# Order of the first loads and of the context's norm in a two-block transformer kernel

## The chip, the cores and the metric

One core of a Trainium2 chip runs the whole kernel. The metric is device time in microseconds (us) of one execution. Before the change three runs gave 2905.84 to 2907.74 us, median 2906.84.

## The reference, cut to what matters

Two transformer blocks follow each other on 512 tokens of width 1024, with 256 context tokens. Only the start of the first block is touched. It computes, in float32:

```python
sh1, sc1, ... = silu(c) @ w_mod + b_mod          # c: one condition vector, w_mod: 1024 x 6144
cm            = silu(c_ctx) @ w_mod[:, :2048] + b_mod[:2048]
hc = rmsnorm(ctx, norm_mix_pre) * (1 + cm[1]) + cm[0]     # 256 context tokens
hx = rmsnorm(x, norm_mix_pre) * (1 + sc1) + sh1           # 512 tokens
features of hc and hx: matmuls with w_in (gdn keys, values, queries, gates, retention keys, values)
```

Behind it come a depthwise convolution, a chunked retention and a delta rule, a mixture of 64 experts, and a second block with neighbourhood attention and 16 larger experts. None of their code is changed.

## The kernel before, in words

The kernel is a list of stages. Each stage gives one function for each engine (`pe`, `dve_`, `act`, `pool`, `sp`); each engine runs the stages' functions one behind the other, so the order of the work on an engine is the order in the code, written out by hand. Engines wait for one another through counted semaphores: `up` names a step that is counted when it is done, `at` gives the count to wait for.

**first_rows (from line 376)** loads and normalises. SP issues, in this order, the condition vector (line 398), tiles 0 and 1 of x, all of the constants (line 400: 3083 columns, the identity in the first 128), the second block's condition vector, and pieces 0, 2, 4, 6 of the modulation weights (line 403; a piece is 128 rows of w_mod by 2048 columns, 1 MB). ScalarE issues tiles 2 and 3 of x (line 406), the two context tiles (line 407), the biases and gain in column form (`modcol`, line 408) and pieces 1, 3, 5, 7 (line 410). The four tiles of x and two of ctx are numbered 0 to 5. For each, ScalarE squares and sums a row (line 418) and takes the root (line 420), VectorE takes the reciprocal (line 444) and scales the tile (line 448), TensorE turns it by eight transposes against the identity (line 483) into two PSUM banks, and ScalarE (line 433) and VectorE (line 437) each copy one half to `HT`, the transposed tokens, whose columns 0 to 511 are x and 512 to 767 are ctx. TensorE starts this only when the constants have come.

Behind the six tiles TensorE multiplies the two condition vectors with the eight pieces, in order k = 0 to 7, four matmuls each (line 490), into rows of bank 0. ScalarE and VectorE copy the four rows to SBUF (lines 427 and 455), tiny matmuls turn them into columns (line 499), VectorE adds biases and forms scales (lines 459 and 462), and then modulates `HT` in place (line 469): eight instructions for the columns of x, `tokens, 0, k`, and eight for those of ctx, `tokens, 1, k`.

**projections (from line 505)** has groups of eight accumulating matmuls. SP issues three small loads (lines 549 to 551) and, at line 555, the 2 MB chunks of w_in; the first two need no wait, the next ones wait for the end of the chunk two before. Group 0 (line 582) takes the first 128 outputs of chunk 1 over the 512 columns of x, and needs chunk 1 and `tokens, 0, k` for each k; group 1 takes the same outputs over the 256 columns of ctx and waits for `tokens, 1, 7`. The groups go on in such pairs. ScalarE (line 593) and VectorE (line 598) evict them, and they, like POOL with its padding (line 639), wait for `tokens, 1, 7` before they begin.

Of the kernel before, what the change touches and what calls it, by code (L numbers as in the profile page):

```python
# [8 lines left out]
ALU = mybir.AluOpType  # L9
# [85 lines left out]
NCONST = CONSTS.shape[1]  # L95
# [280 lines left out]
def first_rows(K):  # L376

    S, C, I, ps, msb, HT = K.S, K.C, K.I, K.ps, K.msb, K.HT
    rows_at = K.area(K.R0, K.R0 + 4096)
    hb, trash = [rows_at(1024) for _ in range(3)], rows_at(1024)  # L380
    low, high = K.area(K.keep1, K.keep1 + 17716), K.area(K.keep1 + 27708)
    cx = high(2048).rearrange("p (t d) -> p t d", t=2)
    ring = [low(2048) for _ in range(7)] + [high(2048)]
    ss, modcol, mods, scales = K.tiny(6), K.tiny(24), K.tiny(32), K.tiny(16)
    came_w = [S.dma(f"modw{k}") for k in range(8)]
    came_c, came_c2, came_b, came_const = S.dma("cvec"), S.dma("cvec2"), S.dma("modb"), S.dma("consts")
    came_t = [S.dma("x"), S.dma("gains"), S.dma("cx")]
    mm, dve, act_ = S("first_mm"), S("first_dve"), S("first_act")
    tiles = [K.X[:, i, :] for i in range(4)] + [cx[:, i, :] for i in range(2)]
    K.first = dve  # L390
    x_rows = I["x"].rearrange("(t p) d -> p t d", p=128)
    pairs = lambda ap: ap.rearrange("p (n o) -> p n o", o=2)

    def bank(i, half):
        return ps[2 + (2 * i + half) % 6]

    def sp(e):
        e.dma_start(K.scT[0], I["cT"]).then_inc(*came_c.up())
        e.dma_start(K.X[:, 0:2, :], x_rows[:, 0:2, :]).then_inc(*came_t[0].up("x", 0))
        e.dma_start(K.CT, I["consts"]).then_inc(*came_const.up())  # L400
        e.dma_start(K.scT[1], I["cT_2"]).then_inc(*came_c2.up())
        for k in range(0, 8, 2):
            e.dma_start(ring[k], I["w_mod"][0, k]).then_inc(*came_w[k].up())

    def act(e):
        e.dma_start(K.X[:, 2:4, :], x_rows[:, 2:4, :]).then_inc(*came_t[1].up("x", 1))
        e.dma_start(cx, I["ctx"].rearrange("(t p) d -> p t d", p=128)).then_inc(*came_t[2].up("x", 2))
        e.dma_start(modcol, I["modcol"]).then_inc(*came_b.up("first"))
        for k in range(1, 8, 2):
            e.dma_start(ring[k], I["w_mod"][0, k]).then_inc(*came_w[k].up())  # L410
        e.wait_ge(*came_c.at())
        e.activation(K.scT[0], K.scT[0], ACT.Silu).then_inc(*act_.up("silu", 0))
        e.wait_ge(*dve.at("eps"))
        for i in range(6):
            r = ss[:, i:i + 1]
            e.wait_ge(*came_t[i // 2].at("x", i // 2))
            e.wait_ge(*act_.now())
            e.activation(trash, tiles[i], ACT.Square, accum_out=r).then_inc(*act_.up("sq", i))
            e.wait_ge(*act_.at("sq", i))
            e.activation(r, r, ACT.Sqrt, bias=K.eps, scale=1.0 / 1024).then_inc(*act_.up("rms", i))  # L420
            if i:
                out_act(e, i - 1)
        out_act(e, 5)
        e.wait_ge(*mm.at("rows"))
        for g in (2, 3):
            r = slice(32 * g, 32 * g + 2)
            e.activation(msb[r, 0, :], ps[0][r, :], ACT.Copy).then_inc(*act_.up("row", g))
        e.wait_ge(*came_c2.at())
        e.activation(K.scT[1], K.scT[1], ACT.Silu).then_inc(*act_.up("silu", 1))

    def out_act(e, i):
        e.wait_ge(*mm.at("T", i, 0))
        e.activation(HT[:, 0:4, i * 128:i * 128 + 128], heads(bank(i, 0)[:, :]), ACT.Copy).then_inc(*act_.up("out", i))

    def out_dve(e, i):
        e.wait_ge(*mm.at("T", i, 1))
        e.tensor_copy(HT[:, 4:8, i * 128:i * 128 + 128], heads(bank(i, 1)[:, :])).then_inc(*dve.up("out", i))

    def dve_(e):
        e.memset(K.eps, EPS).then_inc(*dve.up("eps"))  # L440
        for i in range(6):
            r = ss[:, i:i + 1]
            e.wait_ge(*act_.at("rms", i))
            e.reciprocal(r, r).then_inc(*dve.up("rms", i))
            e.wait_ge(*dve.at("rms", i))
            if i >= 3:
                e.wait_ge(*mm.at("T", i - 3, 1))
            e.tensor_scalar(hb[i % 3], tiles[i], r, None, ALU.mult).then_inc(*dve.up("scaled", i))
            if i:
                out_dve(e, i - 1)  # L450
        out_dve(e, 5)
        e.wait_ge(*mm.at("rows"))
        for g in (0, 1):
            r = slice(32 * g, 32 * g + 2)
            e.tensor_copy(msb[r, 0, :], ps[0][r, :]).then_inc(*dve.up("row", g))
        e.wait_ge(*came_b.at("first"))
        e.wait_ge(*mm.at("columns"))
        for g in range(4):
            e.tensor_tensor(pairs(mods[:, 8 * g:8 * g + 8]), pairs(ps[1 + g][:, 0:8]), per_row(modcol[:, 4 * g:4 * g + 4], 4, 2),
                            ALU.add).then_inc(*dve.up("mods", g))  # L460
        e.wait_ge(*dve.at("mods", 3))
        e.scalar_tensor_tensor(out=pairs(scales), in0=pairs(mods[:, 16:32]), scalar=1.0, in1=per_row(modcol[:, 16:24], 8, 2),
                               op0=ALU.add, op1=ALU.mult).then_inc(*dve.up("scales"))
        e.wait_ge(*dve.at("scales"))
        e.wait_ge(*act_.at("out", 5))
        for c, cols in enumerate((slice(0, 512), slice(512, 768))):
            for k in range(8):
                at = 2 * k + c
                e.tensor_scalar(HT[:, k, cols], HT[:, k, cols], scales[:, at:at + 1], mods[:, at:at + 1],  # L469
                                ALU.mult, ALU.add).then_inc(*dve.up("tokens", c, k))  # L470

    def pool(e):
        e.wait_ge(*dve.at("scales"))

    def pe(e):
        e.wait_ge(*came_const.at())
        for i in range(6):
            e.wait_ge(*dve.at("scaled", i))
            for half in range(2):
                if i >= 3:  # L480
                    e.wait_ge(*(dve if half else act_).at("out", i - 3))
                for q in range(4):
                    x = e.transpose(bank(i, half)[:, hs(q)], hb[i % 3][:, hs(half * 4 + q)], K.ident)
                x.then_inc(*mm.up("T", i, half))
        e.wait_ge(*act_.at("silu", 0))
        for k in range(8):
            e.wait_ge(*came_w[k].at())
            quarters = ring[k].rearrange("p (f g y) -> p g f y", f=2, g=4)
            for g in range(4):
                x = e.matmul(ps[0][32 * g:32 * g + 2, :].rearrange("p (f y) -> p f y", f=2), K.scT[0][:, k, :],  # L490
                             quarters[:, g], start=(k == 0), stop=(k == 7), skip_group_check=True)
        x.then_inc(*mm.up("rows"))
        for g in range(4):
            r = slice(32 * g, 32 * g + 2)
            e.wait_ge(*(dve if g < 2 else act_).at("row", g))
            if g:
                e.wait_ge(*(dve if g == 2 else act_).at("out", 3 + g // 3))
            for q in range(4):
                x = e.matmul(ps[1 + g][:, 2 * q:2 * q + 2], msb[r, 0, hs(q)], K.ident[r, 32 * g:32 * g + 2], start=True, stop=True)
        x.then_inc(*mm.up("columns"))  # L500

    return pe, dve_, act, pool, sp


def projections(K):
# [51 lines left out]
    def pe(e):  # L557
        for i, (kind, ci, dst, where, _) in enumerate(groups):
            if i == 1:
                e.wait_ge(*K.first.at("tokens", 1, 7))  # L560
            if i == of(ci)[0]:
                e.wait_ge(*(came_w[ci % 2].at(ci) if ci else came_ab.at()))
            if i >= 8:
# [35 lines left out]

    def act(e):  # L600
        e.wait_ge(*K.first.at("tokens", 1, 7))
        for i, g in enumerate(groups):
            if g[1] == 4 and i == of(4)[0]:
                for b in range(12):
# [5 lines left out]

    def dve_(e):
        e.wait_ge(*K.first.at("tokens", 1, 7))
        for i, g in enumerate(groups):
            if g[1] < 4 and g[4] == "V":
                take_dve(e, i)
# [19 lines left out]

    def pool(e):
        e.wait_ge(*K.first.at("tokens", 1, 7))
        for n, c in enumerate((0, 513, 514, 771)):
            e.memset(FM[:, :, c:c + 1], 0.0).then_inc(*pool_.up("pad", n))
        e.wait_ge(*act_.at("out", of(4)[-1]))  # L640
        K.rope_k.pool(e)
# [3083 lines left out]
```

## Time and profile before

| | |
|---|---|
| median of 3 runs | 2906.84 us |
| the profiled execution's own time | 2897.68 us |
| its span in the trace | 2896.0 us |
| TensorE busy | 2550.2 us, 88% of the span |
| VectorE, ScalarE, POOL busy | 868.8, 434.8, 462.1 us |
| mean granted TensorE clock | 0.966 of full |
| HBM read and written | 769.63 and 39.94 MB |

The profile is of one execution. Busy time of an engine is the time in which it had an instruction running; the chain that ended last is followed back from the last instruction, at each step to what released it. Times in a timeline count from the start of the span, which is 1.68 us shorter than that execution's time. A float32 matmul of the kernel shows in the trace as two instructions; a transpose shows as one. `PEclk` is the granted clock of TensorE: 1.00 is 2.4 GHz and 0.50 is 1.2 GHz.

### The profile page before, as it was taken

What the parts mean: (1) busy time and instruction counts of PE and PEld (TensorE: products, weight loads), DVE (VectorE), ACT (ScalarE), POOL (GpSimd) and SP (SyncE); (2) the same over time, 40 slices, a digit from 0 to 9 for tenths busy, and PEclk for the clock granted to TensorE, in tenths of its full rate; (3) what the DMA queues carried; (4) which work ended last, traced back from release to release, by engine and by line L of the source; (5) the groups of instructions that cost most, each with busy time, mean ns of one, the idle gap of its engine ahead of it and who ended that gap; (6) DMA issues with size and microseconds to landing.
All of it is one profiled execution on the core that took longest, in us unless ns stands there. A gap on an engine that the chain in (4) does not pass through costs nothing.

```text
span 2896.0 us, 35205 instructions
## 1 busy us (share of the span) xinstructions
PE 2550.2 (88%) x14664; PEld 1226.6 (42%) x14664; DVE 868.8 (30%) x1539; ACT 434.8 (15%) x940; POOL 462.1 (16%) x374
## 2 busy tenths in 40 slices
PE   6999788899999898889898799959988888888896
PEld 3545556644445444444444345533332223322232
DVE  2045467630235411111111388540211121111212
ACT  2024233210031111111111303410000000000001
POOL 0002444330010343333434101010000000000000
PEclk9999999999999999999999999979999999999999
DMA  5110565342124799999999522359999999999997
GB/s 242 58 58 1 181 223 173 112 167 87 58 91 174 290 379 392 366 346 365 371 392 372 190 109 90 147 196 398 425 425 427 426 426 426 425 427 425 426 427 299
DMA packets 107829, 797.50 MB, mean 275 GB/s; under 512 B 19346, under 2 KB 19778, under 8 KB 56216
## 3 DMA queue, kind: packets, MB, share of 16 engines
q1 hardware_dynamic: 83144, 747.20, 63.2%
q0 software_dynamic: 22688, 39.64, 5.6%
q10 hardware_dynamic: 1840, 8.40, 0.7%
q8 instruction: 118, 1.93, 0.3%
q14 instruction: 39, 0.32, 0.0%
HBM read 769.63 MB, written 39.94 MB: 280 GB/s over the span
## 4 chain that ended last, share of the span: by engine, by line
PE 55%; DMA 30%; DVE 10%; issue 3%; ACT 1%; POOL 1%; SPq 0%; POOLq 0%; ACTq 0%; DVEq 0%
DMA arena<-in_w_down 15%; PE b L3420 8%; DMA yd<-arena 7%; PE b L1641 6%; PE b L2122 5%; PE b L582 4%; PE b L3435 3%; DVE arena L2904 3%; PE b L584 3%; PE b L3460 3%; DMA arena<-in_w_gu 2%; PE b L2140 2%; DMA arena<-h2d,arena 2%; DMA arena<-in_w_mod 2%; PE b L1708 2%
## 5 line engine op out<-in xcount | busy, mean ns | idle before, releaser
L3420 PE MATMUL b<-arena 128*64 128x512 f32 x2048 | 453.1, 600 | 20.2 <-DMA arena<-in_w_up 9.6
L2122 PE MATMUL b<-arena 128*64 128x256 f32 (+1 forms) x3072 | 316.3, 387 | 12.7 <-DMA arena<-in_w_gu 11.3
L3420 PEld LDWEIGHTS b<-arena 128*64 128x64 f32 x2048 | 156.1, 137 | 313.6 <-issue 278.8
L3435 PE MATMUL b<-arena 128*64 128x512 f32 x1024 | 232.2, 597 | 64.1 <-DMA arena<-in_w_down 54.0
L2122 PEld LDWEIGHTS b<-arena 128*64 128x64 f32 (+1 forms) x3072 | 185.7, 131 | 116.8 <-DMA arena<-in_w_gu 13.3
L2481 POOL DMA_INDIRECT yd<-arena x96 | 151.3, 1576 | 317.2 <-ACT arena L2224 145.0
L2140 PE MATMUL b<-arena 128*64 128x512 f32 (+1 forms) x768 | 169.9, 623 | 0.7 <-issue 0.7
L2431 DVE TENSOR_TENSOR arena<-arena,b 128x128 f32<-128x128 f32 x84 | 24.2, 288 | 486.7 <-ACT arena L2217 460.4
L3435 PEld LDWEIGHTS b<-arena 128*64 128x64 f32 x1024 | 72.0, 135 | 223.2 <-issue 115.0
L3558 DVE TENSOR_TENSOR arena<-arena,b 128x512 f32<-128x512 f32 x32 | 20.6, 684 | 470.4 <-PE b L3420 470.4
L1641 PE MATMUL b<-arena 128*128 128x512 f32 x370 | 159.3, 591 | 0.8 <-DVE arena L1451 0.8
L3589 POOL DMA_INDIRECT arena<-h2d,arena x8 | 7.6, 954 | 707.5 <-PE b L3405 678.4
L3460 PE MATMUL b<-arena 64*128 64x512 f32 x256 | 103.4, 687 | 16.1 <-DVE arena L3544 15.2
L3474 ACT ACTIVATE arena<-b 128x512 f32<-128x512 f32 x32 | 17.4, 596 | 648.0 <-PE b L3420 648.0
L582 PE MATMUL b<-arena 128*128 128x512 f32 (+1 forms) x320 | 112.6, 513 | 1.4 <-DVE arena L469 1.4
L2833 PE MATMUL b<-arena 128*128 128x512 f32 x256 | 110.8, 593 | 0.9 <-ACT arena L286 0.9
L1641 PEld LDWEIGHTS b<-arena 128*128 128x128 f32 x370 | 69.8, 189 | 89.7 <-issue 88.7
L2224 ACT ACTIVATE arena<-b,arena 128x512 f32<-128x512 f32 x84 | 57.9, 689 | 304.6 <-DMA yd<-arena 190.8
L2188 PE MATMUL b<-arena 128*128 128x128 f32 x336 | 57.5, 296 | 51.0 <-DMA arena<-h2d,arena 50.8
L2452 POOL DMA_INDIRECT arena<-h2d,arena x84 | 89.9, 1070 | 41.2 <-issue 24.4
L3544 DVE TENSOR_TENSOR arena<-arena,b 128x512 f32<-128x512 f32 x128 | 82.5, 685 | 43.5 <-PE b L3460 43.3
L2904 DVE SCALAR_TENSOR_TENSOR arena<-arena 128x512 f32<-128x512 f32 x120 | 90.3, 752 | 4.1
(528 smaller groups left out, 2965.4 us busy)
## 6 DMA issues: line engine op xcount, KB each, us to landing
arena<-in_w_gu SPq DMA_DIRECT2D x65, 2048.0 KB, 8.8
arena<-in_w_down SPq DMA_DIRECT2D x54, 2048.0 KB, 34.1
arena<-in_w_gate SPq DMA_DIRECT2D x48, 2048.0 KB, 38.1
arena<-in_w_up SPq DMA_DIRECT2D x47, 2048.0 KB, 38.8
arena<-in_w_dn SPq DMA_DIRECT2D x65, 1024.0 KB, 10.7
arena<-in_w_mod SPq DMA_DIRECT2D x80, 512.0 KB, 5.3
arena<-in_w_in SPq DMA_DIRECT2D x18, 2048.0 KB, 8.9
arena<-in_w_up SPq DMA_DIRECT2D x34, 1024.0 KB, 36.4
```

The lines of the kernel that those rows point to most:

```text
L582: x = e.matmul(p[:, 0:n], w[:, k, hs(f)], HT[:, k, lo:lo + n], start=(k == 0), stop=(k == 7))
L584: x = e.matmul(p[:, :], HT[:, k, hs(where)], w[:, k, :], start=(k == 0), stop=(k == 7))
L1641: x = e.matmul(p[:, :], HT[:, k, hs(t)], w[:, at:at + 512], start=(k == 0), stop=(k == 7))
L2122: x = e.matmul(ps[i % 2][to:to + rows, 0:256], XGT[i % 2][:, k % 4, at:at + rows], GUB[place_of(w)][:, k, j * 256:(j + 1) * 256], start=(k ...
L2140: x = e.matmul(ps[4 + q % 2][to:to + rows, :], HDT[q % 2][:, at:at + rows], DNB[place_of(w)][:, j, c * 512:(c + 1) * 512], start=(j == 0), ...
L2452: e.indirect_dma_start(XG[i % 6], None, K.h2d2, off(GI.bitcast(U32)[:, b:b + 1]), bounds_check=1023, oob_is_err=False).then_inc(*came_xg[i ...
L2481: e.indirect_dma_start(K.yd[n % 3], off(to.bitcast(U32)), Y[i % 4], None, bounds_check=1023, oob_is_err=False, compute_op=ALU.add).then_in ...
L2833: x = e.matmul(p[:, :], w[:, k, hs(where)], HT[:, k, 0:512], start=(k == 0), stop=(k == 7))
L2904: e.scalar_tensor_tensor(out=CY[:, b, :], in0=VC[:, b, k:k + 512], scalar=cw[:, b, k:k + 1], in1=CY[:, b, :], op0=ALU.mult, op1=ALU.add).t ...
L3420: x = e.matmul(ps[b + c][64 * hf:64 * hf + 64, :], XS[:, kb, (n % 2) * 64:(n % 2) * 64 + 64], w[kb % 2][:, u * 512:u * 512 + 512], start=( ...
L3435: x = e.matmul(p[64 * hf:64 * hf + 64, :], H[:, c * 4 + j, hi * 64:hi * 64 + 64], w[i // 2][:, (i % 2) * 1024 + hf * 512:(i % 2) * 1024 + ...
L3460: e.matmul(back_to[n, t, hf][:, :], ST[n % 2][r, hs(t)], Y2[n % 2][r, :], start=True, stop=True).then_inc(*mm.up("back", n, t, hf))
```

## The change

SP loads only the identity (128 columns, 64 KB) at the old place of the constants, and the other 2955 columns behind its pieces of the modulation weights, under a semaphore `wout0` that a later stage uses too. ScalarE issues the load of ctx behind its pieces. The norm, transposes and copies of the two context tiles leave the loop of the first six: ScalarE squares them behind its row copies; VectorE scales them behind the modulation of x and modulates them when they have been turned and copied; TensorE turns them between group 0 and group 1 of the projections. The engines wait once for the rest of the constants at the start of the projections' work (TensorE ahead of group 1).

```diff
--- before.py
+++ after.py
@@ -384,6 +384,7 @@
     ss, modcol, mods, scales = K.tiny(6), K.tiny(24), K.tiny(32), K.tiny(16)
     came_w = [S.dma(f"modw{k}") for k in range(8)]
     came_c, came_c2, came_b, came_const = S.dma("cvec"), S.dma("cvec2"), S.dma("modb"), S.dma("consts")
+    came_rest = S.dma("wout0")
     came_t = [S.dma("x"), S.dma("gains"), S.dma("cx")]
     mm, dve, act_ = S("first_mm"), S("first_dve"), S("first_act")
     tiles = [K.X[:, i, :] for i in range(4)] + [cx[:, i, :] for i in range(2)]
@@ -397,36 +398,44 @@
     def sp(e):
         e.dma_start(K.scT[0], I["cT"]).then_inc(*came_c.up())
         e.dma_start(K.X[:, 0:2, :], x_rows[:, 0:2, :]).then_inc(*came_t[0].up("x", 0))
-        e.dma_start(K.CT, I["consts"]).then_inc(*came_const.up())
+        e.dma_start(K.CT[:, 0:128], I["consts"][:, 0:128]).then_inc(*came_const.up())
         e.dma_start(K.scT[1], I["cT_2"]).then_inc(*came_c2.up())
         for k in range(0, 8, 2):
             e.dma_start(ring[k], I["w_mod"][0, k]).then_inc(*came_w[k].up())
+        e.dma_start(K.CT[:, 128:NCONST], I["consts"][:, 128:NCONST]).then_inc(*came_rest.up("consts"))
 
     def act(e):
         e.dma_start(K.X[:, 2:4, :], x_rows[:, 2:4, :]).then_inc(*came_t[1].up("x", 1))
-        e.dma_start(cx, I["ctx"].rearrange("(t p) d -> p t d", p=128)).then_inc(*came_t[2].up("x", 2))
         e.dma_start(modcol, I["modcol"]).then_inc(*came_b.up("first"))
         for k in range(1, 8, 2):
             e.dma_start(ring[k], I["w_mod"][0, k]).then_inc(*came_w[k].up())
+        e.dma_start(cx, I["ctx"].rearrange("(t p) d -> p t d", p=128)).then_inc(*came_t[2].up("x", 2))
         e.wait_ge(*came_c.at())
         e.activation(K.scT[0], K.scT[0], ACT.Silu).then_inc(*act_.up("silu", 0))
         e.wait_ge(*dve.at("eps"))
-        for i in range(6):
-            r = ss[:, i:i + 1]
-            e.wait_ge(*came_t[i // 2].at("x", i // 2))
-            e.wait_ge(*act_.now())
-            e.activation(trash, tiles[i], ACT.Square, accum_out=r).then_inc(*act_.up("sq", i))
-            e.wait_ge(*act_.at("sq", i))
-            e.activation(r, r, ACT.Sqrt, bias=K.eps, scale=1.0 / 1024).then_inc(*act_.up("rms", i))
+        for i in range(4):
+            square(e, i)
             if i:
                 out_act(e, i - 1)
-        out_act(e, 5)
+        out_act(e, 3)
         e.wait_ge(*mm.at("rows"))
         for g in (2, 3):
             r = slice(32 * g, 32 * g + 2)
             e.activation(msb[r, 0, :], ps[0][r, :], ACT.Copy).then_inc(*act_.up("row", g))
+        square(e, 4)
+        square(e, 5)
+        out_act(e, 4)
+        out_act(e, 5)
         e.wait_ge(*came_c2.at())
         e.activation(K.scT[1], K.scT[1], ACT.Silu).then_inc(*act_.up("silu", 1))
+
+    def square(e, i):
+        r = ss[:, i:i + 1]
+        e.wait_ge(*came_t[i // 2].at("x", i // 2))
+        e.wait_ge(*act_.now())
+        e.activation(trash, tiles[i], ACT.Square, accum_out=r).then_inc(*act_.up("sq", i))
+        e.wait_ge(*act_.at("sq", i))
+        e.activation(r, r, ACT.Sqrt, bias=K.eps, scale=1.0 / 1024).then_inc(*act_.up("rms", i))
 
     def out_act(e, i):
         e.wait_ge(*mm.at("T", i, 0))
@@ -438,17 +447,11 @@
 
     def dve_(e):
         e.memset(K.eps, EPS).then_inc(*dve.up("eps"))
-        for i in range(6):
-            r = ss[:, i:i + 1]
-            e.wait_ge(*act_.at("rms", i))
-            e.reciprocal(r, r).then_inc(*dve.up("rms", i))
-            e.wait_ge(*dve.at("rms", i))
-            if i >= 3:
-                e.wait_ge(*mm.at("T", i - 3, 1))
-            e.tensor_scalar(hb[i % 3], tiles[i], r, None, ALU.mult).then_inc(*dve.up("scaled", i))
+        for i in range(4):
+            scaled(e, i)
             if i:
                 out_dve(e, i - 1)
-        out_dve(e, 5)
+        out_dve(e, 3)
         e.wait_ge(*mm.at("rows"))
         for g in (0, 1):
             r = slice(32 * g, 32 * g + 2)
@@ -462,26 +465,47 @@
         e.scalar_tensor_tensor(out=pairs(scales), in0=pairs(mods[:, 16:32]), scalar=1.0, in1=per_row(modcol[:, 16:24], 8, 2),
                                op0=ALU.add, op1=ALU.mult).then_inc(*dve.up("scales"))
         e.wait_ge(*dve.at("scales"))
-        e.wait_ge(*act_.at("out", 5))
+        e.wait_ge(*act_.at("out", 3))
         for c, cols in enumerate((slice(0, 512), slice(512, 768))):
+            if c:
+                scaled(e, 4)
+                scaled(e, 5)
+                out_dve(e, 4)
+                out_dve(e, 5)
+                e.wait_ge(*act_.at("out", 5))
+                e.wait_ge(*dve.at("out", 5))
             for k in range(8):
                 at = 2 * k + c
                 e.tensor_scalar(HT[:, k, cols], HT[:, k, cols], scales[:, at:at + 1], mods[:, at:at + 1],
                                 ALU.mult, ALU.add).then_inc(*dve.up("tokens", c, k))
 
+    def scaled(e, i):
+        r = ss[:, i:i + 1]
+        e.wait_ge(*act_.at("rms", i))
+        e.reciprocal(r, r).then_inc(*dve.up("rms", i))
+        e.wait_ge(*dve.at("rms", i))
+        if i >= 3:
+            e.wait_ge(*mm.at("T", i - 3, 1))
+        e.tensor_scalar(hb[i % 3], tiles[i], r, None, ALU.mult).then_inc(*dve.up("scaled", i))
+
     def pool(e):
         e.wait_ge(*dve.at("scales"))
 
+    def turned(e, i):
+        e.wait_ge(*dve.at("scaled", i))
+        for half in range(2):
+            if i >= 3:
+                e.wait_ge(*(dve if half else act_).at("out", i - 3))
+            for q in range(4):
+                x = e.transpose(bank(i, half)[:, hs(q)], hb[i % 3][:, hs(half * 4 + q)], K.ident)
+            x.then_inc(*mm.up("T", i, half))
+
+    K.first_turned, K.came_rest = turned, came_rest
+
     def pe(e):
         e.wait_ge(*came_const.at())
-        for i in range(6):
-            e.wait_ge(*dve.at("scaled", i))
-            for half in range(2):
-                if i >= 3:
-                    e.wait_ge(*(dve if half else act_).at("out", i - 3))
-                for q in range(4):
-                    x = e.transpose(bank(i, half)[:, hs(q)], hb[i % 3][:, hs(half * 4 + q)], K.ident)
-                x.then_inc(*mm.up("T", i, half))
+        for i in range(4):
+            turned(e, i)
         e.wait_ge(*act_.at("silu", 0))
         for k in range(8):
             e.wait_ge(*came_w[k].at())
@@ -494,7 +518,7 @@
             r = slice(32 * g, 32 * g + 2)
             e.wait_ge(*(dve if g < 2 else act_).at("row", g))
             if g:
-                e.wait_ge(*(dve if g == 2 else act_).at("out", 3 + g // 3))
+                e.wait_ge(*(dve if g == 2 else act_).at("out", 1 if g == 3 else 3))
             for q in range(4):
                 x = e.matmul(ps[1 + g][:, 2 * q:2 * q + 2], msb[r, 0, hs(q)], K.ident[r, 32 * g:32 * g + 2], start=True, stop=True)
         x.then_inc(*mm.up("columns"))
@@ -557,7 +581,10 @@
     def pe(e):
         for i, (kind, ci, dst, where, _) in enumerate(groups):
             if i == 1:
+                K.first_turned(e, 4)
+                K.first_turned(e, 5)
                 e.wait_ge(*K.first.at("tokens", 1, 7))
+                e.wait_ge(*K.came_rest.at("consts"))
             if i == of(ci)[0]:
                 e.wait_ge(*(came_w[ci % 2].at(ci) if ci else came_ab.at()))
             if i >= 8:
@@ -599,6 +626,7 @@
 
     def act(e):
         e.wait_ge(*K.first.at("tokens", 1, 7))
+        e.wait_ge(*K.came_rest.at("consts"))
         for i, g in enumerate(groups):
             if g[1] == 4 and i == of(4)[0]:
                 for b in range(12):
@@ -610,6 +638,7 @@
 
     def dve_(e):
         e.wait_ge(*K.first.at("tokens", 1, 7))
+        e.wait_ge(*K.came_rest.at("consts"))
         for i, g in enumerate(groups):
             if g[1] < 4 and g[4] == "V":
                 take_dve(e, i)
@@ -635,6 +664,7 @@
 
     def pool(e):
         e.wait_ge(*K.first.at("tokens", 1, 7))
+        e.wait_ge(*K.came_rest.at("consts"))
         for n, c in enumerate((0, 513, 514, 771)):
             e.memset(FM[:, :, c:c + 1], 0.0).then_inc(*pool_.up("pad", n))
         e.wait_ge(*act_.at("out", of(4)[-1]))
```

## Rows read from the trace of the kernel before

**Rows 1.** The page's chain that ended last, shares of the span.

```profile
PE 55%; DMA 30%; DVE 10%; issue 3%; ACT 1%; POOL 1%; SPq 0%; POOLq 0%; ACTq 0%; DVEq 0%
```

**Rows 2.** Chain in order of time, near the start: start us, us, what.

```profile
4.77 30.20 DMA arena<-in_w_mod
...
41.98 0.56 DVE arena L469
...
42.67 43.30 PE b L582 x128
```

**Rows 3.** Windows: length, busy (count) of PE, PEld, DVE, ACT, POOL; PEclk, DMA, GB/s.

```profile
2.00:41.70 39.70, 20.55 (x144) 12.04 (x144) 11.00 (x24) 17.32 (x31) 0.00 (x0) 0.93 1.02 413
...
51.60:86.00 34.40, 34.40 (x116) 20.84 (x118) 1.28 (x3) 2.39 (x4) 0.00 (x0) 1.00 0.00 1
86.00:300.00 214.00, 212.49 (x755) 115.77 (x755) 89.55 (x114) 52.49 (x97) 31.76 (x15) 1.00 0.11 40
```

**Rows 4.** DMA queues and issues, 0 to 90 us.

```profile
q1 hardware_dynamic: 2061, 12.19, 33.6%
q10 hardware_dynamic: 1264, 6.30, 17.5%
...
arena<-in_consts SPq DMA_DIRECT2D x1, 1541.5 KB, 13.1
...
arena<-in_ctx ACTq DMA_DIRECT2D x1, 1024.0 KB, 10.5
...
arena<-in_modcol ACTq DMA_DIRECT2D x1, 12.0 KB, 13.1
```

**Rows 5.** Issue line 555, the one between 10 and 12 us.

```profile
DMA to landing us min/median/max: 31.3/31.3/31.3
```

**Rows 6.** Timeline: start us, us, engine, line, op, count, idle before.

```profile
10.45 5.48 SPq L555 DMA_DIRECT2D arena<-in_w_in  x2
...
35.02 1.90 PE L490 MATMUL b<-arena 128*2 128x512 f32 x16 [0.96 <-DMA arena<-in_w_mod]
...
51.64 0.60 ACT L593 ACTIVATE arena<-b 128x512 f32<-128x512 f32 x1 [11.92 <-PE b L582]
```

**Rows 7.** Windows again, of stretches with one clock.

```profile
0.00:14.90 14.90, 0.00 (x0) 0.00 (x0) 0.98 (x3) 5.25 (x8) 0.20 (x4) 1.00 0.87 341
14.90:22.30 7.40, 5.71 (x32) 4.99 (x32) 4.65 (x9) 6.28 (x16) 0.00 (x0) 1.00 1.02 419
22.30:25.70 3.40, 1.47 (x12) 1.08 (x11) 2.71 (x6) 2.50 (x6) 0.00 (x0) 1.00 1.01 422
25.80:29.10 3.30, 3.30 (x20) 1.43 (x21) 0.91 (x2) 0.60 (x1) 0.00 (x0) 0.50 1.01 420
39.40:46.20 6.80, 5.37 (x18) 3.26 (x18) 4.78 (x15) 0.31 (x2) 0.00 (x0) 0.50 0.74 316
...
309.10:312.40 3.30, 3.30 (x18) 3.30 (x17) 0.00 (x0) 0.00 (x0) 0.08 (x1) 0.50 0.02 5
```

**Rows 8.** Timeline, 20 to 28 us: tiles of the token norm.

```profile
20.89 1.06 ACT L418 ACTIVATE arena<-arena 128x1024 f32<-128x1024 f32 x1
...
22.95 1.06 ACT L418 ACTIVATE arena<-arena 128x1024 f32<-128x1024 f32 x1
...
23.42 1.09 PE L483 MATMUL b<-arena 128*128 128x128 f32 x8 [0.97 <-DVE arena L448]
...
25.48 1.75 PE L483 MATMUL b<-arena 128*128 128x128 f32 x8 [0.96 <-DVE arena L448]
...
27.27 0.69 DVE L437 COPY arena<-b 128x512 f32<-128x512 f32 x1 [1.25 <-PE b L483]
```

**Rows 9.** Groups by form, 41 to 51.6 us, VectorE's modulation.

```profile
L469 DVE TENSOR_SCALAR arena<-arena 128x512 f32<-128x512 f32 x8 | 3.7, 547 | 0.0
L469 DVE TENSOR_SCALAR arena<-arena 128x256 f32<-128x256 f32 x8 | 2.7, 418 | 0.0
```

**Rows 10.** Timeline of TensorE around 308 us.

```profile
308.24 0.46 PE L1039 MATMUL b<-arena 128*128 128x128 f32 x2 [3.60 <-DVE arena L1081]
```

## The prediction

> **What bounds the kernel now.** The chain on the profile's page [rows 1] is mostly TensorE and DMA. The change touches only the first 60 of 2896 us, so I read the chain there, in order of time [rows 2]. It goes through a transfer of modulation weights that ends at 4.77 + 30.20 = 34.97 us, two last steps of row matmuls, the small column matmuls and the modulation on VectorE, and from 42.67 us through an unbroken run of projection matmuls at line 582 (each float32 matmul shows as two instructions, so group 0 has 16). Group 0 ends at 51.6 us, when its eviction starts [rows 6]; from there to 300 us TensorE is busy 34.40 of 34.40 and 212.49 of 214 us [rows 3]. A delay of group 1 is therefore a delay of everything behind it.
>
> What holds the beginning? The DMA engines are full (share 1.02) from 2 to 41.7 us, at 413 GB/s, and empty from 51.6 on [rows 3]. The list of issues says what they move: x, consts (1541.5 KB), ctx (1024 KB), the modulation weights, the first projection weights [rows 4]. These last are issued at 10.45 us and land 31.3 us later [rows 5, 6], at 41.75 us. The first modulated token tile is done at 41.98 + 0.56 = 42.54 us, and TensorE starts at 42.67 [rows 2]. So two things end together: the chain names in_w_mod, because that way came last, but in_w_in was only 0.8 us from being named.
>
> **The change, part by part.**
>
> 1. *Order of loads.* 1541.5 - 64 = 1477.5 KB of consts (1.51 MB, SP queue) and 1024 KB of ctx (1.05 MB, ScalarE queue) go behind the modulation weights. At 413 GB/s these are 3.7 and 2.5 us. How much earlier the last modulation piece lands (it is on SP) has two bounds: 3.7 us if the other queue has drained its ctx by then, 6.2 if all of ctx is still behind. The ScalarE queue has the fewer bytes (6.30 MB against 12.19 [rows 4]), so it drains first: I take 3.7, a landing at 31.3. The rows end 1.9 us later [rows 6], at 33.2. From there to the first token tile it was 41.98 - 36.92 = 5.1 us, so that is now at 38.3, and TensorE could begin at 39.0.
>
> 2. *The projection weights don't move.* The rest of consts stands ahead of them on SP, ctx drains on the other queue before: the same bytes in either order. They land at about 41.75 again. SP has one more issue to make, and in_w_in is issued some 20 us ahead of its turn, so that costs 0. TensorE starts at 41.75 + 0.13 (the latency from 42.54 to 42.67) = 41.9, 0.8 us earlier. But group 0 starts at the low clock: 0.50, 1.2 instead of 2.4 GHz, until 46.2 [rows 7]. If that ends there again, half of the 0.8 is won. I take **-0.6** (bounds 0 and -0.8).
>
> 3. *Norms of ctx.* ScalarE took 2.06 us a tile (20.89 to 22.95, with an eviction) [rows 8]: two tiles behind the row copies, which end near 34.5, take until 38.6. VectorE's two scalings, in the same pitch of 2.06 at most, come behind the tokens of x, 3.7 us [rows 9] from 38.3: by 46.2. TensorE is in group 0 until about 51, so this costs 0; without that cover it would be some 4 us. ScalarE's second silu with its table load moves behind the ctx evictions, under VectorE's tokens. That tiles 4 and 5 leave the row stage gains 0, as the rows wait for weights.
>
> 4. *Transposes of ctx on TensorE.* They were in the shade of the loads; now they stand between groups 0 and 1. A tile's eight take 1.09 us [rows 8], two tiles: **+2.2**.
>
> 5. *Their eviction.* The tokens of ctx wait for VectorE's last copy: 0.69 us, and 0.04 ahead of it (25.48 + 1.75 = 27.23 to 27.27) [rows 8]. ScalarE's half is earlier and covered. **+0.75**.
>
> 6. *Tokens of ctx.* Eight instructions of 128x256, 2.7 us [rows 9]. They ran to 41.98 + 6.3 = 48.3 under group 0; now TensorE waits for the eighth: **+2.7**, and 0.15 for the semaphore to TensorE (0.13 before). Queued behind that wait is all the rest of TensorE's work; POOL's pads and the first evictions of ScalarE and VectorE wait for the same signal. The added waits for the rest of consts cost 0: it lands near 35, behind the modulation weights' 31.3 by its own 3.7 us.
>
> 7. *The clock.* Parts 5 and 6 leave TensorE idle for 3.6 us. The nearest row is its idle 3.60 us before 308.24 [rows 10]: behind it the clock was 0.50 from 309.1 to 312.4 [rows 7], 3.4 us, of which half is lost, 1.7. Bounds 0 and 3.4 (two such stretches); I take **+1.7**.
>
> Sum: -0.6 + 2.2 + 0.75 + 2.7 + 0.15 + 1.7 = **+6.9 us**. All work from group 1 on hangs on TensorE here, the third chunk's weights wait for chunk 1 in the code, and later transfers wait for buffers that computation frees, so I pass the sum on one to one. For the profiled execution it gives 2897.68 + 6.9 = 2904.6. The shown runs' median, 2906.84, is 9.2 us above that execution; the sum goes onto it: 2906.84 + 6.9 = **2913.7**.
>
> The clock needs a second look. From 22.3 to 25.7 us TensorE did nothing but transposes, 1.47 us of them, and the clock was 0.50 next; from 14.9 to 22.3 it did 5.71 us of them at 1.00. But 1.00 stands there from 0 to 14.9 too, with no work at all [rows 7], so these rows don't decide whether transposes hold the clock. The Trainium skill says in "TensorE: Matmul & The Clock Gate" (Part 4: PE-mode transpose) that a transpose doesn't count as TensorE being busy in the way a matmul does. By that rule the low level would begin inside the new transposes, the third rival below; the sum would then be +8.6 in place of +6.9.
>
> **Rivals.** A measurement of this kernel can tell some 0.2%, 5.8 us, from no change.
>
> *No fall of the clock.* For it: idle 0.96 us before 35.02 [rows 6] left no mark. Against: the 3.60 us row, of the very length. 6.9 - 1.7 = +5.2: 2912.0.
>
> *The saving reaches the projections.* If in_w_in came 6.2 us earlier too, at 35.6, the rows would be the limit: modulation weights at 28.8, rows done at 30.7, tokens at 35.8, TensorE at 36.5, 6.2 us earlier, and group 0 might escape the low stretch (-1.7). With parts 4 to 6 (+5.8) that is -2.1: 2904.7, not slower. It decides at a landing of in_w_in before about 37. For it: the chain gives in_w_mod 30.20 us and in_w_in none. Against: no byte is taken from ahead of in_w_in on its queue.
>
> *The clock falls inside the transposes.* Eight of them took 1.75 us where the clock was partly low [rows 8], 0.7 more, and a low stretch that begins earlier can be followed by a second; I put 1.0 on that. 6.9 + 0.7 + 1.0 = +8.6: 2915.4.
>
> *The change doesn't do what it says.* Small pieces (the identity's 512 B rows, the condition vectors) hold the SP queue while ScalarE's runs ahead, and the last modulation piece lands at 34.97 as before. For it: modcol, next behind ctx on ScalarE's queue, needed 13.1 us to land where ctx needed 10.5 [rows 4], though it is 12 KB: small pieces can hold a queue for at least 2.6 us. Against: the bytes of part 1, which count whichever queue is held. Part 2 then gives 0: +7.5, 2914.3.
>
> **Numbers.** Forecast 0.53; no fall of the clock 0.19; fall in the transposes 0.12; weights not earlier 0.07; saving reaches the projections 0.09. The range goes from 2909.5 (+2.7: a third of the way from the first rival to the second) to 2917.5 (+10.7: two low stretches, no gain at the start, the transposes slowed); most of the early rival and the tails of the two dearer rivals lie outside. The forecast is only 1.1 us above the limit of 5.8, so of its 0.53 some 0.08 falls short of it; the first rival gives 0.16 to "same" and 0.03 above, the two dearer rivals 0.17 above and 0.02 below; of the rival with the early projections 0.04 is "same" or above and 0.05 beyond -5.8, should the row stage shrink further. Slower 0.65, same 0.30, faster 0.05.
>
> **What would show it.** Right: the last row matmul near 33 us; the first line-582 matmul near 41.9, held by in_w_in; 16 transposes near 51, then a wait of about 3.6 us for VectorE's second eight modulations and a clock of 0.50 behind it; group 1 five us later than before. Wrong: a first projection matmul before 40, a gap under 2.5 us, or a later wait that is shorter by what the beginning lost.

## The result, and the profile after

The change makes the kernel slower. Over 22 runs each the median is 2910.82 us against 2903.44; the ratio is 1.003, 95% interval 1.0020 to 1.0039, so +5.8 to +11.3 us. A second set, beside later experiments, gave 1.0021 (1.0010 to 1.0032), +6.1 us. That is 0.1 to 0.4 percent; it counts as slower because both intervals stay above 1. The forecast was +6.9. The absolute forecast, 2913.7, came out 2.9 us too high, because it started from the median of three runs, 2906.84, and that of 22 runs of the same kernel is 2903.44. One run of the later experiment e8, at 4432.89 us, stands apart from all others and is left out of its ratio.

The chain at the beginning of the changed kernel, in order of time (start us, us, what), which answers to [rows 2]:

```profile
11.32 29.05 DMA arena<-in_w_in
...
40.41 8.85 PE b L609 x16
49.26 1.76 PE b L500 x16
...
51.05 0.70 DVE arena L446
...
51.85 2.69 DVE arena L479 x8
...
54.58 36.15 PE b L609 x112
...
905.15 11.78 PE b L2093 x64
```

The transfer named is now in_w_in, not in_w_mod. Behind group 0 (line 609, 582 before) stand the ctx transposes (line 500), VectorE's last copy and the eight ctx tokens; only then does group 1 begin, at 54.58 where it began behind 51.6. The same stretch on TensorE, with the idle time ahead of each piece:

```profile
31.37 1.90 PE L514 MATMUL b<-arena 128*2 128x512 f32 x16 [0.74 <-DMA arena<-in_w_mod]
34.07 2.71 PE L523 MATMUL b<-arena 2*128 2x2 f32 x32 [0.80 <-DVE arena L458]
40.41 8.85 PE L609 MATMUL b<-arena 128*128 128x512 f32 x16 [3.63 <-DMA arena<-in_w_in]
49.10 1.91 PE L500 MATMUL b<-arena 128*128 128x128 f32 x16
54.58 7.75 PE L609 MATMUL b<-arena 128*128 128x256 f32 x22 [3.57 <-DVE arena L479]
...
313.00 0.46 PE L1069 MATMUL b<-arena 128*128 128x128 f32 x2 [3.60 <-DVE arena L1111]
```

The last row is the mark that I use from here on: the first solve matmul of the delta rule, behind an idle 3.60 us (3.61 in one trace) in every kernel. It was at 308.24 [rows 10] and is at 313.00: **+4.76 us**. Each trace is one execution, and the mark has a scatter of its own: a second trace of the changed kernel has it 2.7 us later (below). But it can be taken apart into pieces that are read to a tenth of a microsecond, where the runs' total scatters by some 15 us.

The clock, by windows (length, busy of PE, PEld, DVE, ACT, POOL; PEclk, DMA share, GB/s):

```profile
37.10:43.80 6.70, 3.38 (x4) 1.51 (x5) 5.75 (x16) 0.55 (x3) 0.00 (x0) 0.50 1.01 426
43.90:54.00 10.10, 7.11 (x29) 3.88 (x27) 3.54 (x9) 2.70 (x4) 0.00 (x0) 1.00 0.07 30
54.20:57.40 3.20, 2.82 (x7) 2.28 (x8) 0.33 (x2) 0.60 (x1) 0.24 (x4) 0.50 0.00 0
57.60:86.00 28.40, 28.40 (x88) 16.42 (x88) 1.28 (x3) 1.20 (x2) 0.00 (x0) 1.00 0.00 1
```

The transposes still ran at 1.00; the clock fell at the end of the wait and stayed at 0.50 for the first 3 us of group 1.

The profiled execution's span grew by 12.5 us, not by 4.8. Most of the rest is one place, 64 matmuls at line 2093 (2063 before). In the changed kernel's chain above they took 11.78 us. The chain of the kernel before, then that of the changed kernel profiled a second time:

```profile
900.10 7.33 PE b L2063 x64
```

```profile
904.89 7.33 PE b L2093 x64
```

The windows show the clock at 0.62 from 905 to 915 us in the first profile of the changed kernel and at 1.00 from 900 to 910 in that of the kernel before; in the second profile the same program took 7.33 us. And in e4 below, whose beginning is that of the kernel before with a delay, the same 64 matmuls took long again:

```profile
907.46 11.66 PE b L2065 x64
```

So the excess comes without the change, and the change comes without the excess; nothing ties the two together.

### The profile page after: what moved, and what is told of

Its sections match the earlier page's. It is cut to its first block, busy times and chain, and to the rows that moved or that the text cites. A ratio compares the mean times of both kernels' runs of the same rounds, so it can differ in the third digit from the quotient of the medians.

```text
span 2908.5 us, 35208 instructions
## 1 busy us (share of the span) xinstructions
PE 2553.7 (88%) x14664; PEld 1232.2 (42%) x14664; DVE 868.9 (30%) x1539; ACT 435.1 (15%) x940; POOL 464.6 (16%) x374
## 4 chain that ended last, share of the span: by engine, by line
PE 56%; DMA 29%; DVE 10%; issue 3%; ACT 1%; SPq 1%; POOL 1%; POOLq 0%; ACTq 0%; DVEq 0%
DMA arena<-in_w_down 15%; PE b L3450 8%; DMA yd<-arena 7%; PE b L1671 5%; PE b L2152 5%; PE b L609 4%; PE b L3465 3%; DVE arena L2934 3%; PE b L611 3%; PE b L3490 3%; PE b L2170 3%; DMA arena<-h2d,arena 2%; PE b L1738 2%; PE b L1689 2%; DMA arena<-in_w_gu 2%
## 5 line engine op out<-in xcount | busy, mean ns | idle before, releaser
L3490 PE MATMUL b<-arena 64*128 64x512 f32 x256 | 99.5, 663 | 16.4 <-DVE arena L3574 15.6
L3574 DVE TENSOR_TENSOR arena<-arena,b 128x512 f32<-128x512 f32 x128 | 82.2, 685 | 40.4 <-PE b L3490 40.4
```

What stands on the lines that cost most here:

```text
L3490: e.matmul(back_to[n, t, hf][:, :], ST[n % 2][r, hs(t)], Y2[n % 2][r, :], start=True, stop=True).then_inc(*mm.up("back", n, t, hf))
```

## The experiments

Each experiment was run beside the kernel before. My theory: group 1 is late by the ctx work that was in the shade of the loads (transposes, copy, tokens), and by the clock that the wait costs; group 0 is held by in_w_in and gains little. Rivals: the new order of loads costs something itself; a delay grows or is absorbed later. The columns of the table are the mark minus 308.24, from one trace of each, and the ratio of its runs to those of the kernel before.

| kernel | first projection matmul | mark | ratio (95%) |
|---|---|---|---|
| before | 42.67 | 0 | 1 |
| changed | 40.41 | +4.76 | 1.0030 (1.0020 to 1.0039) |
| changed, again | 41.74 | +7.49 | 1.0021 (1.0010 to 1.0032) |
| e1, constants only | 41.95 | -1.00 | 0.9997 (0.9985 to 1.0008) |
| e11, ctx only | 41.80 | +7.49 | 1.0041 (1.0025 to 1.0058) |
| e2, turned inside group 0 | 41.72 | +0.47 | 1.0001 (0.9988 to 1.0015) |
| e3, filler in the wait | 40.58 | +3.94 | 1.0016 (1.0004 to 1.0028) |
| e4, pure delay of 5.1 us | 42.53 | +5.14 | 1.0018 (1.0006 to 1.0031) |
| e8, pure delay of 10.2 us | 41.86 | +9.42 | 1.0033 (1.0021 to 1.0044) |
| e5, constants behind in_w_in | 40.23 | +4.32 | 1.0028 (1.0013 to 1.0043) |
| e6, before with the constants behind in_w_in | 39.80 | -2.17 | 0.9988 (0.9976 to 1.0000) |
| e10, ctx in the row stage's waits | 38.87 | -3.96 | 0.9988 (0.9975 to 1.0002) |

**e1: the constants alone.** ctx and its norm stay as they were.

```diff
-        e.dma_start(K.CT, I["consts"]).then_inc(*came_const.up())
+        e.dma_start(K.CT[:, 0:128], I["consts"][:, 0:128]).then_inc(*came_const.up())
...
         for k in range(0, 8, 2):
             e.dma_start(ring[k], I["w_mod"][0, k]).then_inc(*came_w[k].up())
+        e.dma_start(K.CT[:, 128:NCONST], I["consts"][:, 128:NCONST]).then_inc(*came_rest.up("consts"))
```

> Only the rest of the constants moves behind the modulation weights; ctx is loaded and normed as in the kernel before. My theory (the loss is the ctx work between groups 0 and 1, the gain is the earlier start of group 0, which is held by in_w_in): first projection matmul near 40.4 to 41.9 us, no gap between group 0 and group 1, group 1 starting at about 49 to 50.5 against 51.4 before, total 1 to 2.5 us less than before, ratio 0.999 to 1.000. Rival (the new order of the loads itself costs something later): group 1 early too, but the total above that of before.

```profile
41.95 20.22 PE L585 MATMUL b<-arena 128*128 128x512 f32 x54 [3.39 <-DMA arena<-in_w_in]
```

One unbroken run from group 0 on, held by in_w_in for 3.39 us. The first matmul comes 0.7 us earlier, the mark 1.0. No cost of the order of the loads shows, neither here nor in the total, whose interval goes from -4.4 to +2.3 us.

**e11: ctx alone.** The changed kernel with the rest of the constants back behind the identity.

> Only the ctx part of the change: ctx late and between groups 0 and 1, the rest of the constants right behind the identity, ahead of the modulation weights. My theory: the last modulation piece lands near 35 again, group 0 starts near 42.6 as before, the gap of 3.57 us and the low clock are there, group 1 starts near 56.5 to 57; +6.5 to +7.5 at the delta rule, total +5 to +9 (ratio 1.002 to 1.003). Rival (the loss needs both parts): below +4.

```profile
41.80 8.61 PE L609 MATMUL b<-arena 128*128 128x512 f32 x16 [1.44 <-DVE arena L479]
50.24 1.91 PE L500 MATMUL b<-arena 128*128 128x128 f32 x16
55.73 4.63 PE L609 MATMUL b<-arena 128*128 128x256 f32 x10 [3.57 <-DVE arena L479]
```

```profile
55.20:61.80 6.60, 6.07 (x14) 4.90 (x15) 0.47 (x2) 0.60 (x1) 0.24 (x4) 0.50 0.00 0
```

The whole loss and more is here: the gap of 3.57 us and, in this execution, a low stretch twice as long (the windows' row). Group 1 starts a little under the range, since group 0 began 0.8 us earlier than expected; the mark is within it. The total, +11.9 us, is beyond the 9 that I allowed, with an interval that begins at 7.3, so it doesn't contradict the mark's 7.49.

**e2: the transposes inside group 0.**

```diff
-                K.first_turned(e, 4)
-                K.first_turned(e, 5)
...
+                    if i == 0 and k == 3:
+                        K.first_turned(e, 4)
+                        K.first_turned(e, 5)
```

> The changed kernel with the 16 ctx transposes in the middle of group 0 (ahead of its fourth step) instead of behind it. My theory: the copies and the ctx tokens are covered by steps 4 to 8, the idle 3.57 us shrinks under 0.7, the low clock behind it goes, and only the transposes' 2 us stay: group 1 starts near 51.4 to 52 against 54.58 in the changed kernel, total 4 to 5 us less than that, about that of before (ratio 0.999 to 1.001). Rival (the transposes or the loads are what costs): 1 us or less gained.

```profile
41.72 4.24 PE L610 MATMUL b<-arena 128*128 128x512 f32 x6 [4.87 <-DMA arena<-in_w_in]
45.80 1.91 PE L500 MATMUL b<-arena 128*128 128x128 f32 x16
47.55 14.79 PE L610 MATMUL b<-arena 128*128 128x512 f32 x42
```

No idle time is left from the first step on, although in_w_in came 1.3 us later than in the changed kernel. Moving one wait under other work takes 4.3 us off the mark of the changed kernel's first trace, and 7.0 off that of its second, whose group 0 began at the same time as here (41.74). What stays over the kernel before, 0.5 us, is the transposes' 1.8 less what the earlier start and an earlier end of the low clock (1.00 from 44.8 on) gained.

**e3: filler in the wait.** Four extra matmuls of which nothing is used:

```diff
                 K.first_turned(e, 5)
+                for _ in range(4):
+                    e.matmul(ps[1][:, :], wr[1][:, 0, 0:128], HT[:, 0, 0:512], start=True, stop=True)
```

> The changed kernel with four extra float32 matmuls (3.4 us, results discarded) in TensorE's wait between the ctx transposes and group 1. Tells the clock's part. If the wait makes the clock fall: the wait stays (group 1 at 54.6), the granted clock stays 1.00 there, and group 2 and all behind start 1.7 us earlier than in the changed kernel. If it was not the wait: a clock of 0.50 near 54 again, nothing gained, or a loss where the matmuls outlast the wait.

```profile
51.48 3.60 PE L587 MATMUL b<-arena 128*128 128x512 f32 x8
55.22 7.16 PE L611 MATMUL b<-arena 128*128 128x256 f32 x24
```

```profile
51.40:55.10 3.70, 3.69 (x11) 1.41 (x9) 3.41 (x10) 1.95 (x3) 0.00 (x0) 1.00 0.01 2
55.20:60.00 4.80, 4.78 (x19) 3.69 (x20) 0.42 (x1) 0.59 (x1) 0.24 (x4) 1.00 0.00 0
```

With TensorE busy the clock stays at 1.00. Group 1 starts 0.6 us later than in the changed kernel (group 0 took 0.5 longer), and still the mark is 0.8 us earlier. From group 1 to the mark it is 312.18 - 55.22 = 256.96 us here, 313.00 - 54.58 = 258.42 in the changed kernel, 315.73 - 57.09 = 258.64 in its second profile and 315.73 - 55.73 = 260.00 in e11. In e5, further down, it is 312.56 - 54.23 = 258.33 us. The kernels e4 and e8, which have no wait there, give 256.87 (313.38 - 56.51) and 256.86 (317.66 - 60.80), as e3 does. So one low stretch costs 1.4 to 1.8 us, the two of e11 3.0 to 3.1. In the runs' total e3 (ratio 1.0004 to 1.0028) can't be told from the changed kernel; the clock's price rests on the traces. The expectation's 1.7 us earlier holds against group 1's start, and not as an absolute time.

**e4 and e8: pure delays.** The kernel before with six and twelve such matmuls between groups 0 and 1.

> The kernel before with six extra float32 matmuls (5.1 us at full clock, results discarded) between groups 0 and 1: a pure delay of the size that the change puts there. If delays pass one to one and nothing else of the change costs: +5.1 us at the start of the delta rule (313.4 instead of 308.24), total +5 within the noise (ratio 1.001 to 1.003). Rival (a later wait takes it up): below +2. Rival (a delay grows later, by the way the later stages fall): above +7.

> The kernel before with twelve extra float32 matmuls (10.2 us) between groups 0 and 1, the double of the pure delay. If a delay passes one to one: +10.2 us at the start of the delta rule (318.5), total +8 to +12.5 (ratio 1.003 to 1.0043). If the later stages grow with a delay: above +14. If they absorb: below +6.

e4's mark is at 313.38, +5.14, and its total +0.18%, 5.2 us. e8's is +9.42, which is 10.2 less the 0.8 us by which its group 0 began earlier, and its total +0.33%, 9.6 us. Up to the mark a delay passes one to one. Behind it only the totals can tell, and they agree with that as far as they go: 1.7 to 9.0 us for the delay of 5.1, 6.1 to 12.8 for that of 10.2. A single trace tells nothing there: the 64 matmuls near 900 us start 7.4 us later than before in e4, 15.6 later in e8, and 4.8 later in the changed kernel's second profile, whose mark was 7.5 late.

**e5: constants behind in_w_in.** The changed kernel, with the rest of the constants issued behind the first chunk.

> The changed kernel with the rest of the constants issued behind the first chunk of projection weights (1.51 MB less ahead of in_w_in). Tells what holds group 0. My theory (in_w_in does): it lands 3.7 us earlier, near 37; group 0 then starts with the tokens, at about 38.2, 2.2 us before the changed kernel's 40.41, and all behind by as much (group 1 near 52.4), total 2 us less. Rival (group 0 is held by the modulation weights or the tokens): start stays at 40.4.

```profile
28.86 5.43 PE L513 MATMUL b<-arena 128*2 128x512 f32 x32 [2.04 <-DMA arena<-in_w_mod]
35.10 3.70 PE L522 MATMUL b<-arena 2*128 2x2 f32 x32 [0.81 <-DVE arena L457]
40.23 3.52 PE L610 MATMUL b<-arena 128*128 128x512 f32 x4 [1.43 <-DVE arena L478]
...
54.23 8.10 PE L610 MATMUL b<-arena 128*128 128x256 f32 x23 [3.57 <-DVE arena L478]
```

```profile
29.70:33.10 3.40, 3.35 (x20) 0.39 (x16) 0.00 (x0) 0.00 (x0) 0.00 (x0) 0.51 1.06 407
```

A miss. in_w_in landed at 9.14 + 29.0 = 38.1 us (38.1 to 38.2 in e6 and e10 too), against 40.4 to 41.9 in the kernels that load all the constants ahead of it. So group 0 no longer waits for it, but it starts at 40.23, not 38.2. The row stage met a low clock at 29.7, so the rows ended at 34.3 (33.3 in the changed kernel), and the column matmuls took 3.70 us, not 2.71. With the transfer out of the way, the rows are next, at a distance that the clock decides. Behind group 0 stand the same wait and the same low clock, and the total shows no gain over the changed kernel (1.0028 against 1.0030 and 1.0021).

**e6: the kernel before with the constants behind in_w_in**, ctx untouched.

> The kernel before with only two moves: rest of the constants behind the first chunk of projection weights, ctx left where it was before. My theory: modulation weights near 31 to 33, in_w_in near 37 to 38, tokens near 38 to 39.5, group 0 starting near 39 (42.67 before), no gap between groups 0 and 1, group 1 at about 47 to 48 (51.4 before); total 3 to 5 us below the kernel before, ratio 0.998 to 0.9995. Rival: the modulation rows come late because both queues still share, and the start gains less than 2 us.

```profile
39.80 22.50 PE L586 MATMUL b<-arena 128*128 128x512 f32 x60 [1.43 <-DVE arena L470]
```

Unbroken from 39.80, 2.9 us earlier than before; the mark gains 2.2.

**e10: ctx in the waits of the row stage.** From e5: ctx is issued ahead of pieces 5 and 7, normed ahead of the row copies, and turned here:

```diff
         for k in range(8):
+            if k == 4:
+                turned(e, 4)
+                turned(e, 5)
             e.wait_ge(*came_w[k].at())
```

> The changed kernel with ctx loaded ahead of pieces 5 and 7, its two tiles turned ahead of the fifth row step, where TensorE waits about 2 us for a modulation piece, and the rest of the constants behind the first projection weights. If all of the ctx work fits into waits for loads: last row matmul at 33.3 as in the changed kernel, tokens and in_w_in both near 38.1, group 0 from about 38.2 (if the clock stays at 1.00 in the rows; up to 2 us later if it falls), no gap behind it, group 1 near 46.5 against 51.4 before; total 3 to 5 us below the kernel before, ratio 0.998 to 0.999. If the transposes push the rows: start near 40, as in the variant that keeps ctx in front (39.80).

```profile
27.50 1.96 PE L500 MATMUL b<-arena 128*128 128x128 f32 x16
...
29.39 1.90 PE L517 MATMUL b<-arena 128*2 128x512 f32 x16
...
32.03 1.90 PE L517 MATMUL b<-arena 128*2 128x512 f32 x16 [0.73 <-DMA arena<-in_w_mod]
...
38.87 23.36 PE L612 MATMUL b<-arena 128*128 128x512 f32 x66 [1.43 <-DVE arena L479]
```

The transposes fill the wait before piece 4, the rows end at 33.9, and group 0 starts at 38.87 and runs on. The mark is 3.96 us earlier than before. Both e6 and e10 have ratios of 0.9988, with intervals that reach 1.0000 and 1.0002: by the mark they are the shorter beginnings, by the total they are just at the edge of what runs can tell.

**The changed kernel again.**

> The changed kernel once more, beside the others. Its trace had group 1 only 4.8 us late at the delta rule but the whole span 12.5 us longer and the runs' ratio at 1.003 (8.7 us). If the excess over 5 us is the way the clock and the transfers of the late stages happen to fall in one execution: again near +5 at the delta rule, another excess in the span (0 to 10 us either way), ratio 1.001 to 1.003. If the change causes it: the same jumps at the same places (4.5 us near 900 us), span again 10 us or more longer.

```profile
41.74 2.08 PE L609 MATMUL b<-arena 128*128 128x512 f32 x2 [4.51 <-DVE arena L479]
...
51.61 1.91 PE L500 MATMUL b<-arena 128*128 128x128 f32 x16
57.09 5.19 PE L609 MATMUL b<-arena 128*128 128x256 f32 x15 [3.57 <-DVE arena L479]
```

```profile
37.50:47.50 10.00, 5.76 (x7) 2.52 (x8) 5.79 (x17) 0.60 (x3) 0.00 (x0) 0.50 0.70 297
```

Here in_w_in was issued at 11.70 and landed 30.0 us later, at 41.7. The profile names VectorE as what ended the wait, because the last of its eight x modulations ended then too; but the first step of group 0 needs only the first of them, which started at 37.97, so the landing is what it waited for. The clock stayed low until 47.5, so group 0 started 0.9 us earlier than before and still ended no earlier: at 51.8, against about 51.5 (its eviction began at 51.64 [rows 6]). The mark is +7.49 instead of +4.76. Neither the jump near 900 us nor a growth of the span by 10 us came back (the span was 7.9 longer). The expectation of +5 at the mark missed by that much: the change's size depends on where the clock's low stretches and the landing fall.

## Why the prediction was right

- *Loads.* Said: the last modulation piece at 31.3, the rows' end at 33.2. Seen: the last two steps from 31.37 to 33.27.
- *Start of group 0.* Said: held by in_w_in, which stays at 41.75, start at 41.9, worth -0.6, with bounds of 0 and -0.8. The holder was right; the size is the term of the sum that missed. The landing was 11.32 + 29.05 = 40.4 in the first profile, where the start gained 2.3 us and kept it to the end of group 0 (49.26). In the second the landing was 41.7 and the start gained 0.9, but the longer low clock took it all and some 0.3 us more. So the term was -2.3 in one execution and about +0.3 in the other, outside its bounds on either side. With -2.3 the first mark's sum is -2.3 + 1.8 + 0.7 + 2.8 + 0.1 + 1.6 = 4.7, against 4.76 seen; with +0.3 the second's is 7.3, against 7.49. That the forecast of +6.9 came so near to the runs' total is therefore in part luck: neither trace of the changed kernel has its mark there, one lies 2.1 us below and one 0.6 above. Why the landing of one program differs by 1.3 us the traces don't show.
- *Start of group 1.* Said: five us later than before, near 56.5. Seen: 54.58 and 57.09. The first projection matmul at 40.41 came within half a microsecond of the sign of being wrong, a start before 40.
- *From rows to tokens.* I took 5.1 us; it was 4.25 (33.27 to 37.52), since the columns ran at 1.00 (2.71 us, not 3.53). It changed nothing, as in_w_in came later.
- *Norms of ctx.* Covered by group 0, as said: VectorE's scalings were done at 43.
- *Transposes.* Said +2.2, seen 1.76: I had counted two separate groups of eight at 1.09 us, and the sixteen came in one row.
- *Eviction, tokens, wait.* Said 0.75 and 2.7 and an idle time of 3.6; seen 0.73, 2.69 and 3.57 (rows above), in every kernel with that order.
- *Clock.* Said +1.7 with a low stretch behind the wait; seen 1.4 to 1.8, and 3.0 to 3.1 in e11, within the bounds. The four traces with the idle wait (the two of the changed kernel, e5, e11) all have the low stretch, and none without it has one there. e3 keeps everything but the idle time: filled, the wait leaves the clock at 1.00.
- *One to one.* e4 and e8 show it up to the mark; for the whole kernel their totals agree with it within 3 to 4 us.
- *The transposes' own effect on the clock.* The Trainium skill's sentence in "TensorE: Matmul & The Clock Gate" (Part 4: PE-mode transpose), that a transpose doesn't count as TensorE being busy like a matmul, would have had the clock fall within them. In the four kernels with the transposes ahead of the wait they ran at 1.00 (1.91 us for sixteen each time), and in e3 sixteen of them followed by matmuls left it at 1.00. In the row stage the clock did fall between transposes in some traces (to 0.50 at 20.7 us in e2), but there TensorE had been idle for 0.97 us just ahead, so that doesn't tell the two apart. These few are too short to settle the rule; they show that the rival's price wasn't paid.
- *The rivals.* "The saving reaches the projections" fell: in_w_in came 1.4 us earlier at most, not 6. "No fall of the clock" fell with the windows at 54.2 and in e11. "The change doesn't do what it says" fell with the last modulation piece, which was there at 31.3 and not at 34.97.
- *Two sums.* The upper end of the range, +10.7, is more than the terms that it names: one more low stretch (1.7), no gain at the start (0.6) and slower transposes (0.7) on top of 6.9 make 9.9. And the rival with the early projections leaves out the 1.7 us of part 7, though its wait between the groups would be the same; with it the rival stood at -0.4, not at -2.1.

## What to carry to other kernels

When work is moved out of a stage that waits for loads, look at where it lands: two tiles' transposes were free in the shade of a transfer and cost 7 us between two matmul groups, with their copy, their tokens and the clock; the gain at the start of group 0 paid back between nothing and 2.3 us of it. Ask first whether the bytes that are moved back were really ahead of the transfer that ends last; here they were still ahead of in_w_in, and only e5, e6 and e10 moved any, those of the constants, behind it. And to judge a change of 0.2% by its cause, take a mark soon behind it and split the time up to it into pieces, in more than one trace of each kernel: the pieces (a wait, a group, a low stretch) were told apart to 0.2 us, the mark as a whole moved by 2.7 us between two executions of one program, and the totals needed a dozen runs to show 6.

## What the runs showed that I had not expected

The landing of in_w_in took two values with the same bytes ahead of it, 40.4 to 40.5 us (the changed kernel, e3) and 41.7 to 41.9 (the changed kernel again, e2, e1, e11). The second chunk, issued behind it, landed at 46.5 to 46.7 either way, in both traces of the changed kernel, in e2, in e3 and in the kernel before, so the loads as a whole were not faster. And the place of the clock's low stretches moves from execution to execution of one program: in the changed kernel group 0 took 8.85 us in one and 10.03 in the other, and 64 matmuls at 905 us took 11.78 and 7.33. One such stretch is worth a quarter of this change.
